# Context inside the first retention head, an early gate piece 0, and a reordered fill in a one-core block kernel

**Trace summary.** One profiled execution on the slowest core, in us unless ns is written; L12 is line 12 of the kernel. 1 busy time (PEld: TensorE's weight loads), 2 busy tenths in 40 slices (PEclk: granted clock), 3 DMA queues, 4 the chain that ended last, 5 costly groups with the idle time before them and its releaser, 6 DMA issues.

```text
span 2331.7 us, 24105 instructions
## 1 busy us (share of the span) xinstructions
PE 1985.6 (85%) x8169; PEld 1230.7 (53%) x8169; DVE 1368.0 (59%) x3068; ACT 599.0 (26%) x1422; POOL 815.8 (35%) x586
## 2 busy tenths in 40 slices
PE   4899989889977999899887887787787888887787
PEld 3688877778767999454333333343333333333332
DVE  4322224544447353377777777767767777777765
ACT  5111123333333231242221221222122221222223
POOL 0322232211112333134444444444444444444441
PEclk8999999999999999999999899999999999999998
DMA  7111112121211133289999999999999999999996
GB/s 297 55 38 53 45 71 101 64 81 63 81 73 55 37 109 114 108 354 374 422 421 421 421 415 422 421 399 421 422 398 421 413 420 422 409 404 421 422 421 277
DMA packets 87741, 628.75 MB, mean 270 GB/s; under 512 B 9856, under 2 KB 11744, under 8 KB 13536
## 3 DMA queue, kind: packets, MB, share of 16 engines
q0 software_dynamic: 73728, 536.90, 55.7%
q1 hardware_dynamic: 13920, 90.71, 10.4%
HBM read 625.48 MB, written 2.10 MB: 269 GB/s over the span
## 4 chain that ended last, share of the span: by engine, by line
PE 52%; DMA 30%; DVE 11%; ACT 3%; issue 2%; DVEq 2%; POOL 0%; SPq 0%; ACTq 0%
PE ps L771 13%; DMA region_ab<-in_peer_uv,wring 11%; PE ps L415 10%; DMA work<-in_peer_uv,wring 9%; PE ps L422 8%; PE ps L423 8%; PE ps L424 8%; DMA wring<-in_peer_uv,wring 5%; DMA region_u<-in_peer_uv,wring 2%; PE ps L572 2%; DMA region_ab<-in_ctx 1%; DVE region_ab L1500 1%; DVE work L1500 1%; PE ps L520 1%; PE ps L599 1%
## 5 line engine op out<-in xcount | busy, mean ns | idle before, releaser
L1577 POOL DMA_INDIRECT work<-in_peer_uv,wring x188 | 219.5, 1168 | 344.4 <-PE ps L771 265.9
L1577 POOL DMA_INDIRECT region_ab<-in_peer_uv,wring x186 | 212.9, 1145 | 262.3 <-PE ps L771 245.7
L1500 DVE CUSTOM_DVE_ANT_0 work<-work,region_z 128x1024 f32<-128x1024 f32 x188 | 228.3, 1225 | 125.0 <-DMA work<-in_peer_uv,wring 118.1
L1500 DVE CUSTOM_DVE_ANT_0 region_ab<-region_ab,region_z 128x1024 f32<-128x1024 f32 x186 | 225.5, 1225 | 114.5 <-DMA region_ab<-in_peer_uv,wring 107.5
L771 PE MATMUL ps<-work,wring 128*128 128x512 f32 x380 | 185.7, 638 | 38.7 <-ACT wring L800 38.7
L771 PE MATMUL ps<-region_ab,tables 128*128 128x512 f32 x380 | 183.0, 628 | 38.2 <-ACT tables L800 38.2
L771 PE MATMUL ps<-work,tables 128*128 128x512 f32 x372 | 178.4, 626 | 42.9 <-ACT tables L800 42.9
L800 ACT ACTIVATE wring<-wring 128x4 f32<-128x4 f32 (+2 forms) x162 | 33.6, 207 | 691.2 <-DVE wring L1500 690.6
L771 PE MATMUL ps<-region_ab,wring 128*128 128x512 f32 x364 | 177.2, 635 | 37.2 <-ACT wring L800 37.2
L422 PE MATMUL ps<-w_slots,u_hi 128*128 128x256 f32 (+1 forms) x416 | 144.7, 348 | 18.2 <-POOL w_slots L1616 6.6
L771 PEld LDWEIGHTS ps<-work,wring 128*128 128x128 f32 x380 | 76.2, 204 | 144.4 <-issue 118.5
(11 more groups left out here) (252 smaller groups left out, 3952.5 us busy)
## 6 DMA issues: line engine op xcount, KB each, us to landing
region_z<-in_w_mod SPq DMA_DIRECT2D x16, 1024.0 KB, 4.8
wring<-in_w_ret SPq DMA_DIRECT2D x8, 1024.0 KB, 6.7
region_z<-in_w_gate SPq DMA_DIRECT2D x8, 1024.0 KB, 4.8
region_ab<-in_w_branch SPq DMA_DIRECT2D x8, 1024.0 KB, 4.9
wring<-in_w_q SPq DMA_DIRECT2D x8, 1024.0 KB, 6.0
wring<-in_w_diff SPq DMA_DIRECT2D x4, 1536.0 KB, 8.5
tables<-in_w_diff SPq DMA_DIRECT2D x4, 1536.0 KB, 7.9
wring<-in_w_mod SPq DMA_DIRECT2D x2, 2048.0 KB, 14.9
```

The source lines that it names most:

```text
L1500: dve.tensor_tensor_reduce(rows, rows, f_sb[:, t, :], 1.0, 0.0, ALU.mult, ALU.add, dots[:, b, e:e + 1]).then_inc(s("dots_done"), 1)
L1577: pool.indirect_dma_start(out=slot[i % NSLOTS], out_offset=None, in_=peer_uv[:, :], in_offset=bass.IndirectOffsetOnAxis(ap=idxs[:, n % NT, ...
```

**Timings so far.**

| what | value |
|---|---|
| median of 3 runs | 2337.62 us (2335.19 to 2338.83) |
| profiled execution, its time and its span | 2333.48 us, 2331.7 us |
| TensorE busy | 1985.6 us, 85% of the span |
| VectorE, ScalarE, GpSimd busy | 1368.0, 599.0, 815.8 us |
| mean granted clock of TensorE | 0.954 |
| bytes moved | 628.75 MB, 536.90 MB of them gathers |
| transfer rate, 980 to 1020 / 1020 to 1060 / 1060 to 1100 / 1100 to 1200 us | 390 / 308 / 367 / 422 GB/s |

**Task.**

```python
u  = modulate(rmsnorm(x, pre_mix_g), sh_a, sc_a)         # 512 x 1024
uc = modulate(rmsnorm(ctx, pre_mix_g), csh_a, csc_a)     # 256 x 1024
rq, rk, rv, rg, dq, dk, dv, gr, gd = split_cols(u @ w_in)  # and of uc: keys and values
p_ret  = retention_out(bidir_retention(qr, kr, vr, ...), rg, ret_gn_g, w_br_ret)   # 4 heads
p_diff = diff_out(diff_attention_blocks(qd, k_all, v_all, lam), diff_gn_g, lam_init, w_br_diff)  # 8 heads
mix = (sigmoid(gr) * p_ret + sigmoid(gd) * p_diff) @ w_out
x = x + ga_a * rmsnorm(mix, post_mix_g)
f = modulate(rmsnorm(x, pre_ffn_g), sh_f, sc_f)
x = x + ga_f * rmsnorm(peer_ffn(f, ...), post_ffn_g)
# peer_ffn, for each token and each of 8 heads: scores against 2 x 128 keys, top 16 of each,
# top 16 of the 256 sums, then sum over them of softmax * gelu(f . u_row) * v_row
```

**Modification.** Ramp: the load of the context moves behind the first two loads of retention weights; the context's transposes, scaling and splits move from ahead of head 0 to inside it, and the distances and masks of each retention head from its start to its fourth and fifth step. FILL has modulation piece 0 one step earlier. Gate piece 0 is loaded ahead of the last attention head into the slot that its low part then overwrites, its four products stand in steps 0 to 2 of that head, and ScalarE does the first sigmoids and a gate split before the square roots and not behind them. In the output projection squares are summed straight from PSUM with no copy first, the residual takes fewer passes, and the mixing products, the queries and the top-k parts of the first units are interleaved in another order. Shown is the core of the diff; some helpers, bank numbers and loop forms (counted loops written out) are left out.

```diff
-FIRST_TILE = (0, 1, 2, 4)
-FILL = ((("p", 0), ("p", 1), ("t", 0)), (("p", 2), ("t", 1)),
-        (("t", 2), ("m", 0), ("p", 3), ("p", 4), ("t", 3)), (("t", 4), ("p", 5), ("m", 1)))
+FIRST_TILE = (0, 1, 2, 4, 5)
+FILL = ((("p", 0), ("p", 1), ("t", 0)), (("t", 1), ("p", 2), ("m", 0)),
+        (("t", 2), ("p", 3), ("p", 4), ("t", 3)), (("t", 4), ("p", 5), ("m", 1)))
...
+TOPKS = [(((1, 0), (1, 1)), ((1, 2), (1, 3)), (), ()), (((2, 0), (2, 1)), ((2, 2), (2, 3)), (), ()),
+         (((3, 0), (3, 1)), ((3, 2), (3, 3)), (), ()),
+         (((4, 0), (4, 1)), ((4, 2), (4, 3)), ((5, 0), (5, 1)), ((5, 2), (5, 3)))]
+TOPKS += [tuple(((n + 2, g),) for g in range(4)) for n in range(4, UNITS - 2)] + [((),) * 6] * 2
...
-        load(x_in[:, NT:NTA, :], ctx_v, "ld_ctx")
...
+        load(x_in[:, NT:NTA, :], ctx_v, "ld_ctx")
...
+        sp.wait_ge(s("d_proj"), 6 * (DH - 1))
+        load(slots[0][0], packed(w_gate, 0), "gate_w_0")
         diff_step(DH - 1, 0, ahead=False)
-        for n in range(8):
-            if n == 0:
+        for n in range(1, 8):
+            if n == 1:
+                sp.wait_ge(s("d_aturned"), NT * (DH - 1) + 1)
+            elif n == 2:
                 sp.wait_ge(s("mod_used"), 2 * DH)
-            elif n == 1:
-                sp.wait_ge(s("d_aturned"), NT * (DH - 1) + 1)
             else:
                 sp.wait_ge(s("gate_split"), n - 1)
...
-        for t in range(NT, NTA):
-            turn_x(t)
...
+                    if h == 0 and u in (2, 3):
+                        turn_x(NT + u - 2)
+                    if h == 0 and u in FIRST_TILE:
...
-                if not ahead and t >= 1:
-                    gate_first(t - 1)
                 if t == 0:
                     turn_mod(h)
+                if not ahead:
+                    for u in ((0, 1), (2,), (3,), ())[t]:
+                        gate_first(u)
...
+        mix(0)
+        mix(1)
         keys_of(0, 6)
-        queries_of_tile(0)
-        for i in range(3, 6):
-            mix(i)
-        queries_of_tile(1)
-        mix(6)
+        mix(2, 0, 6)
+        turn_f(0)
+        mix(2, 6)
+        tile_queries(0)
+        mix(3, 0, 1)
+        tile_scores(0)
+        mix(3, 1)
+        mix(4)
+        mix(5)
+        turn_f(1)
+        mix(6, 0, 2)
+        tile_queries(1)
+        mix(6, 2, 3)
+        tile_scores(1)
...
+                if (n, e) == (0, 3):
+                    mix(6, 3)
+                elif (n, e) == (1, 3):
+                    mix(7)
+                elif (n, e) in ((0, 11), (1, 11)):
+                    turn_f(2 + n)
+                    tile_queries(2 + n)
+                    tile_scores(2 + n)
+                elif n == 2:
+                    if e in (7, 15):
+                        query_product(1, e // 15)
+                    if e == 15:
                         key_scores(1)
...
+        scale_u(0)
+        act.wait_ge(s("ret_w_1"), 16)
+        do(slots[1][2], slots[1][0]).then_inc(s("ret_first_hi"), 1)
+        scale_u(1)
+        act.wait_ge(s("ld_ctx"), 16)
+        act.drain()
+        x_sums(NT, NTA)
+        scale_u(2)
...
+                    if h == 0 and u in (1, 2):
+                        copy_x(NT + u - 1)
+                        scale_u(2 + u)
+                    if u == 4:
+                        masks()
...
+        sigmoids(0, 0, 0, first=True)
+        gate_hi(2, 0)
+        act.wait_ge(s("q_sq"), 1)
+        do(rmsq[:, 0:16], mv.rearrange("p (n j) -> p n j", j=2)[:, :, 1], ACT.Sqrt, bias=eps_t).then_inc(s("br_rms"), 1)
+        do(rmsq[:, 16:48], ssq[:, 16:48], ACT.Sqrt, scale=1.0 / P, bias=eps_t).then_inc(s("br_rms"), 1)
+        sigmoids(1, 0, 1)
+        gate_hi(3, 1)
...
+        def mix_square(i):
 
             t, n = MIX[i]
+            second = MIX[i][0] in [m[0] for m in MIX[:i]]
+            total = half_ss[:, 4 * second + t:4 * second + t + 1]
             act.wait_ge(s("mix"), i + 1)
-            do(f_sb[:, t, n * 512:(n + 1) * 512], ps[:, 4 + i % 2, :]).then_inc(s("mix_out"), 1)
-        def mix_sum(t):
+            if i >= 2:
+                act.drain()
+            do(square_b[:, i % 2 * 512:(i % 2 + 1) * 512], ps[:, 4 + i % 2, :], ACT.Square, accum_out=total)\
+                .then_inc(s("mix_summed"), 1)
             act.drain()
-            do(square_b, f_sb[:, t, :], ACT.Square, accum_out=ss[:, t:t + 1])
-            act.drain()
-            do(rms[:, t:t + 1], ss[:, t:t + 1], ACT.Sqrt, scale=1.0 / D, bias=eps_t).then_inc(s("mix_rms"), 1)
+            if second:
+                do(rms[:, t:t + 1], total, ACT.Sqrt, scale=1.0 / D, bias=half_ms[:, t:t + 1]).then_inc(s("mix_rms"), 1)
+            else:
+                do(half_ms[:, t:t + 1], total, ACT.Identity, scale=1.0 / D, bias=eps_t)
...
+        split_u(0)
+        split_u(1)
+        dve.wait_ge(s("x_rms"), 2)
+        scale_x(NT, NTA)
+        split_u(2)
...
+                    if h == 0 and u in (1, 2):
+                        copy_x(NT + u - 1)
+                        split_u(2 + u)
+                    if u == 3:
+                        distances()
...
+        def mix_scale(i):
+            t, n = MIX[i]
+            dve.wait_ge(s("mix_summed"), i + 1)
+            half = slice(n * 512, (n + 1) * 512)
+            tt(f_sb[:, t, half], ps[:, 4 + i % 2, :], row_ga[:, half], ALU.mult).then_inc(s("mix_scaled"), 1)
+        def residual(t):
 
             dve.wait_ge(s("mix_rms"), t + 1)
             dve.reciprocal(rstd[:, t:t + 1], rms[:, t:t + 1])
             dve.drain()
-            stt(f_sb[:, t, :], f_sb[:, t, :], rstd[:, t:t + 1], row_ga, ALU.mult, ALU.mult)
-            dve.drain()
-            tt(x1[:, t, :], x1[:, t, :], f_sb[:, t, :], ALU.add).then_inc(s("x1_ready"), 1)
-        def residual_f(t):
+            stt(x1[:, t, :], f_sb[:, t, :], rstd[:, t:t + 1], x1[:, t, :], ALU.mult, ALU.add).then_inc(s("x1_ready"), 1)
+            dve.drain()
+            tt(f_sb[:, t, :], x1[:, t, :], row_af, ALU.mult)
             dve.wait_ge(s("x1_rms"), t + 1)
             dve.reciprocal(rstd[:, 4 + t:5 + t], rms[:, 4 + t:5 + t])
             dve.drain()
-            stt(f_sb[:, t, :], x1[:, t, :], rstd[:, 4 + t:5 + t], row_af, ALU.mult, ALU.mult)
-            dve.drain()
-            tt(f_sb[:, t, :], f_sb[:, t, :], row_bf, ALU.add).then_inc(s("f_ready"), 1)
+            stt(f_sb[:, t, :], f_sb[:, t, :], rstd[:, 4 + t:5 + t], row_bf, ALU.mult, ALU.add).then_inc(s("f_ready"), 1)
...
+                if n >= 4:
+                    for m, part in TOPKS[n][g]:
+                        topk(m, part)
                 weights(n, g)
-                if g == 1:
+                if (n, g) == (0, 0):
+                    mix_scale(5)
+                if n < 4:
+                    for m, part in TOPKS[n][g]:
+                        topk(m, part)
+                if n < 2 and g in (1, 2):
+                    (mix_scale, residual)[g - 1](6 + n if g == 1 else 2 + n)
+                if g == 1 and n >= 1:
                     accumulate(n - 1)
...
+        mix_scale(0)
+        mix_scale(1)
+        residual(0)
+        mix_scale(2)
         topk(0)
-        residual_x1(1)
-        residual_f(1)
-        first_unit()
-        for n in range(1, UNITS):
+        mix_scale(3)
+        residual(1)
+        mix_scale(4)
+        for n in range(UNITS):
...
-        pool.wait_ge(s("ut_split"), 4)
+        pool.wait_ge(s("ut_split"), 3)
...
-            split([gate_raw[b]], [hi], [slots[b][1]], "gate_split")
+            split([gate_raw[b] if b else slots[0][0]], [hi], [slots[b][1]], "gate_split")
```

More of the change, by code:

```diff
@@ L251, in build @@
     assert at[0] <= 672, at[0]
+    half_ss, half_ms = ssq[:, 0:8], ssq[:, 8:12]
     rowsT = work[:, 0:P]
@@ L441, in turn_x @@
             if t >= 2:
-                pe.wait_ge(s("xt_act"), t - 1)
-                pe.wait_ge(s("xt_dve"), t - 1)
+                pe.wait_ge(s("xt_act"), t if t > NT else t - 1)
+                pe.wait_ge(s("xt_dve"), t if t > NT else t - 1)
+            first = 2 * (t % 2) if t < NT else 0
             for k in range(KT):
-                last = pe.transpose(ps[:, 2 * (t % 2) + k // 4, (k % 4) * P:(k % 4 + 1) * P],
+                last = pe.transpose(ps[:, first + k // 4, (k % 4) * P:(k % 4 + 1) * P],
                                     x_in[:, t, k * P:(k + 1) * P], ident)
@@ L474, in _ @@
         turn_mod1(3)
-        for t in range(NT, NTA):
-            turn_x(t)
-        with pe.Fori(0, RH // 2) as i:
+        for i in range(RH // 2):
             for b in range(2):
@@ L484, in turn @@
                     pe.wait_ge(s("r_tfree"), 6 * h + t + 1)
-                    if t == 1 and b == 0:
-                        pe.wait_ge(s("xt_act"), NTA)
-                        pe.wait_ge(s("xt_dve"), NTA)
                     if t == 1:
@@ L582, in gate_first @@
             pe.wait_ge(s("gate_split"), 1)
+            pe.wait_ge(s("d_row"), 2 * DH + 1)
+            pe.wait_ge(s("d_tfree"), 6 * DH + 2)
```

(185 more changed lines are left out.)

9 lines of the change are left out of this document (removed).

**Outcome.** The median fell from 2338.22 us to 2275.23 us. The profiled execution after took 2276.06 us with a span of 2273.9 us.

A forecast was written before the change was run, and what follows sets the result against it. Up to 979 us TensorE's in-order stream was taken to bound the kernel, with transfers near 420 GB/s from the first gather on. The terms 9 + 9 + 11 + 5 + 4 = 38 us gave 2300 us, range 2284 to 2319.

The forecast's parts named there:

- the new fill order in the attention heads: Attention heads: seven waits for the copied modulation row cost 14.5 us; modulation piece 0 one step earlier takes 9 us off.
- the guess that some of it would return: Attention heads: some of the 14.5 us row wait returns as another wait, so only 9 us are counted.
- The ramp: Before and in head 0: waits of 5.3 and 9.8 us shrink with context and masks moved; 9 of 15 us counted.
- The 6 us taken off: Ramp: context turns move into head 0, where GpSimd's split still meets VectorE, so 9 of 15 us are counted.
- The gates: Last head and roots: 6.84 us hole filled, 3.07 us VectorE operation shrinks, 6.6 us GpSimd wait removed; 11 us counted.
- sigmoids behind the roots: Gates: sigmoids of piece 1 now stand behind the roots and give about 2 us back.
- The output projection and first units: Channel mixer: shorter residual with squares from PSUM brings the first gather 5 us sooner; partly filled transfer dip gives 4.
- what comes off ahead of the first gather comes off the end: Whole kernel: transfers run near 420 GB/s from the first gather, so time saved before it should come off the end.
- The 4 us counted behind the first gather: Channel mixer: the new order partly fills the transfer rate dip at 1020 to 1060 us, 4 us off.
- The strongest other way: Units 2 and 3: late indices idle transfers some 45 us more, ending at 2345 us; slower by over 0.2% had 0.04.

**Why the gain was larger than forecast.**

The direction was forecast rightly, the size was not: 38 us were counted and 62 to 63 came, and the range's lower end of 2284 us lies 9 us above the measured 2275.23.

The main cause of the outcome is the new fill order in the attention heads: added alone to the kernel before it took 28 us off (2306.47 us, ratio 0.9881), nearly half of the whole gain. The forecast had 9 us for it, and this is the step that failed. It saw only the wait for the copied modulation row, 14.5 us in seven waits in the trace of before, took the earlier modulation product as the whole remedy, and marked the sum down on the guess that some of it would return. The same line of the diff also puts the transposes of tile 1 ahead of the projection of tile 2; the forecast gave that move nothing. The runs showed three things in its place:

- The modulation product is not the remedy by itself. Moved one step earlier alone it gave 6 us: the wait for the row went, but the product itself then waited 11.6 us for ScalarE, which had to copy the next value tile first, and that only after VectorE had rotated its tile. So for this move alone the guess that the wait would return was right. The transposes moved ahead of the projection alone gave nothing (2339.1 us, ratio 1.0008). Both together gave 28. With the transposes first, their copies are done while the projection runs, so the modulation product finds its PSUM bank free; and with that product behind the projection, TensorE has work while VectorE rotates.
- A second wait fell too. TensorE's wait for ScalarE's copies, not counted at all, went from 16.3 to 10.4 us between 360 and 640 us; with the row wait of 12.3 that is 18.2 us in this stretch, which holds about six heads.
- The granted clock rose with it (1.00 is 2.4 GHz; a lower mean is a stretch spent partly at 1.2 GHz). Heads before at full clock had 41.9 to 42.0 us of busy TensorE, the heads at 0.96 had 43.5 to 43.7; with the new order, alone or in the whole change, the stretches of 50 us from 350 to 650 us are all at 1.00, while three of the six were below it before, five with the transposes alone moved and two with the modulation product alone moved. That the shorter waits keep the clock up is how it looks; no run changed the clock by itself.

What the waits and what the clock gave can be told apart on equal work. From the value product of the last retention head to the first scores of the last attention head each kernel runs the same 2322 products. The rows are of the kernel before, with the transposes alone moved, with the modulation product alone moved, and with both (stretch, its length, then the busy time and number of instructions of TensorE, its weight loads, VectorE, ScalarE and GpSimd, the granted clock, DMA share, GB/s):

```profile
303.64:679.44 375.80, 336.16 (x2322) 290.76 (x2322) 171.61 (x364) 120.98 (x307) 73.16 (x28) 0.99 0.20 74
304.04:684.45 380.41, 340.39 (x2322) 295.38 (x2322) 170.59 (x364) 120.95 (x307) 73.34 (x28) 0.97 0.20 73
303.01:670.70 367.69, 334.29 (x2322) 288.24 (x2322) 173.76 (x364) 121.94 (x307) 73.35 (x28) 0.99 0.21 75
303.30:650.66 347.36, 330.22 (x2322) 286.08 (x2322) 170.61 (x364) 121.74 (x307) 73.48 (x28) 1.00 0.22 80
```

TensorE's idle time, length less busy, was 39.6, 40.0, 33.4 and 17.1 us. So of the 28.4 us that both moves took off this stretch 22.5 were waits, and 5.9 were busy time of the same products, which goes with the clock. The clock, which could have been the cause in place of the order, thus accounts for about a fifth of it.

The Trainium skill's page "PSUM — Partial Sum Buffer", section "Engine vs sequencer instructions", says that the queues of ScalarE, VectorE and GpSimd are strictly first in, first out. The traces agree: with the modulation product alone moved, ScalarE left finished transposes uncopied behind a value copy that waited for VectorE's rotation, 1.84 us of TensorE's time in one head; with the transposes alone moved, VectorE's row copy started at 524.00 us right behind the softmax's combination, though its product had ended at about 522.2.

The ramp: before, TensorE waited 5.3 us for the first split and 9.8 for a rotation behind the context's work, and 9 of these 15.1 us were counted. Alone this part gave 11 (2322.84 us, ratio 0.9952), and in its trace head 0's value product begins 15.2 us sooner (102.42 us for 117.59). But only the rotation's wait went. The wait for a split starts sooner and grew to 8.3 us, so that TensorE's first projection began 2.9 us sooner (47.36 us for 50.30), and from there to the value product it took 55.1 us for 67.3. The 6 us taken off because GpSimd's split meets VectorE inside the head showed as no wait of TensorE there. Some 6 us were given back between the start of the last attention head (14.5 us sooner) and the first gather (8.8 us sooner). That this is the ramp's doing is not shown: from the start of that head to the output product it lost 5.2 us, and the kernel with the transposes alone moved, whose order of work there is that of before, lost 4.5, both at a granted clock of 0.81 to 0.87 in the second half of the head where the trace of before has 1.00. So the term was too small where it was counted and nearly right at the end.

The gates: 11 us were counted, and alone they gave 5 (2329.45 us, ratio 0.998). The first hole of 6.84 us, ahead of the last head's first transposes, was filled as forecast. But the products only moved: the last step of the head was left with none and got a hole of 3.5 us. The wait of 6.6 us for GpSimd went as forecast, but sigmoids behind the roots cost 4.2 us, not 2, since the earlier gate split now ran beside VectorE's squares, and one step of their chain took 5.12 us where its like took 1.13. From the first scores of the last head to the output product TensorE idled 7.0 us less (21.5 for 28.5), and 2.6 us of that went into longer busy time (230.2 for 227.6 us) for the same products. The low clock in the last head did not go with the first hole, it moved: before, its first two steps were at 0.70 and 0.82; with the gates changed, its second was at 0.83 and its last at 0.74. The Trainium skill's page "SBUF — State Buffer", section "SBUF: two separate sides", states that a VectorE operation with two SBUF inputs and a GpSimd operation that reads SBUF share a port pair under an exclusive lock, so that the one that starts second waits for the whole of the first. The trace agrees: in the whole change the split runs from 683.19 to 687.80 us, and the long step in VectorE's queue, a product of two such inputs, lasts from 683.76 to 688.88, so it ends 1.08 us after the split, about the 1.13 us of its like.

The output projection and first units: 9 us were counted (5 before the first gather, 4 behind it). Alone this part gave 10 (2325.63 us, ratio 0.9956). In the whole change the first gather came 6.2 us sooner against the stage ahead of it, measured from the start of the output product (935.53 to 979.44 us before, 889.65 to 927.32 after), and the transfer rate of the first 121 us after it rose from 353 to 389 GB/s:

```profile
979.44:1100.00 120.56, 112.11 (x361) 58.78 (x360) 85.58 (x202) 43.81 (x90) 48.89 (x41) 0.97 0.90 353
```

before, and after

```profile
927.32:1048.00 120.68, 110.17 (x339) 55.64 (x338) 88.85 (x215) 46.70 (x101) 61.01 (x48) 0.96 0.96 389
```

That what comes off ahead of the first gather comes off the end, as the forecast assumed, held: 52.1 us there, 57.8 at the end of the span. The 4 us counted behind the first gather are less clear: from there to the end it took 1352.3 us before and 1346.6 after, but the five other traces whose work there is unchanged took from 1347.5 to 1350.7. The strongest other way that the forecast named, indices of the second and third unit arriving late, did not occur, as this higher rate shows.

**What to carry to other kernels.**

When a filler is moved inside a pipelined loop, write out each engine's queue for one pass: the cost of an order is the wait at the head of a strict queue, and two moves that give little or nothing alone (6 and 0 us here) can give 28 together. Before marking down a wait that recurs in each pass, look in the other engines' queues for what would wait in its place, and for a second wait that the same change frees. Work moved into a hole leaves a hole where it came from, so the hole's whole length is not the gain.

**What was not expected of the hardware.**

That an order of small fillers went with TensorE's granted clock. Before, with heads of about 47 us that hold 4 to 5 us of idle time, three of six stretches of 50 us had a mean of 0.97; with heads of 44 us that hold about 2 us, in both traces with the new order, all were at 1.00. In the last attention head after the change, whose second to fourth steps of 10 to 12 us hold 2 to 5 us of idle time, it was 0.84, 0.84 and 0.74, after a first step with no idle time at 1.00. But before, two steps of that head with 2.1 and 3.0 us of idle time were at 1.00, so the amount of idle time in a step does not settle it.
